# Low halves of the FFN2 weights made by VectorE alone, 1024 columns at once, in place of 704 there and 320 on GpSimd

## The edit

A block of one of the four kinds of FFN2 has its whole low half made by VectorE in one instruction of 1024 columns. The one block in `POOL_ALONE` (`gate2`, tile 0, block 1) stays with GpSimd, so 65 of the 66 blocks change. Waits follow from the tables `LOW_DVE` and `LOW_POOL`: TensorE and the loads no longer wait for GpSimd at these blocks.

```diff
 POOL_ALONE = (("ga", 0, 1), ("pa", 1, 3), ("wo", 0, 1), ("gate2", 0, 1))
 DVE_ALONE = (("ga", 1, 3), ("gate1", 0, 0), ("up1", 0, 0))
+LATE_KINDS = ("gate2", "up2", "last2", "down2")
...
     if block[:3] in POOL_ALONE:
         return 0
+    if kind in LATE_KINDS:
+        return BLK
     return 11 * (BLK // 16) if kind in TOKEN_KINDS else block[3] if kind == "pair" and b else 0
```

## The computation

```python
def swiglu(h, w_gate_up, w_down):
    g, u = jnp.split(h @ w_gate_up, 2, axis=-1)
    return (jax.nn.silu(g) * u) @ w_down

    h = h + 0.5 * swiglu(rmsnorm(h, ffn1_norm[l]), ffn1_w_gate_up[l], ffn1_w_down[l])
    h = h + hybrid_mixer(rmsnorm(h, mix_norm[l]), w_in[l], ...)      # SSD and HGRN2 branches
    h = h + 0.5 * swiglu(rmsnorm(h, ffn2_norm[l]), ffn2_w_gate_up[l], ffn2_w_down[l])
    return rmsnorm(h, final_norm)[:, N_META:]
```

## The kernel as it stood

| | before |
|---|---|
| time, median of 2 runs | 966.67 us (963.44 and 969.9) |
| the profiled execution | 958.45 us, span 956.6 us on core 1 |
| busy, share of the span | TensorE 92%, VectorE 75%, ScalarE 51%, GpSimd 53% |
| core 1, 860 to 900 us (inside FFN2) | TensorE 39.74 us of 40, VectorE 39.94, ScalarE 31.61, GpSimd 40.00; DMA share 0.97, 328 GB/s |
| core 1, 900 to 957 us | TensorE 49.63 us of 57, VectorE 50.52, ScalarE 37.61, GpSimd 46.67; DMA share 0.70, 237 GB/s |
| granted TensorE clock, 860 to 900 and 900 to 957 us | 1.00 and 0.98 |

### Its profile

One profiled execution on the slowest core, in us unless ns is written; L12 is line 12 of the kernel. 1 busy time (PEld: TensorE's weight loads), 2 busy tenths in 40 slices (PEclk: granted clock), 3 DMA queues, 4 the chain that ended last, 5 costly groups with the idle time before them and its releaser, 6 DMA issues. The chain is left out here.

```text
span 956.6 us, 15381 instructions; the slowest of 8 cores (949.2 to 956.6 us)
## 1 busy us (share of the span) xinstructions
PE 883.9 (92%) x5953; PEld 807.3 (84%) x5953; DVE 713.1 (75%) x971; ACT 483.5 (51%) x684; POOL 507.1 (53%) x355
## 2 busy tenths in 40 slices
PE   5898898999899899997989897799999999889997
PEld 5898898989899899996879695589999998667774
DVE  5777777666678675459999899836655567989997
ACT  6434343334334243445633444845656557677775
POOL 0961232332342234424567474946565656779996
PEclk9999999899999899999989799989999999999999
DMA  8411324222232324532624243643222224999993
GB/s 256 139 59 59 108 80 97 75 101 70 99 103 59 105 70 142 165 115 101 219 66 133 69 130 105 204 159 106 88 67 73 82 88 133 302 332 319 338 329 117
DMA packets 37655, 130.64 MB, mean 137 GB/s; under 512 B 4176, under 2 KB 4432, under 8 KB 37456
## 3 DMA queue, kind: packets, MB, share of 16 engines
q1 hardware_dynamic: 37584, 129.66, 42.8%
HBM read 129.12 MB, written 0.52 MB: 136 GB/s over the span
## 5 line engine op out<-in xcount | busy, mean ns | idle before, releaser
L1715 POOL TENSOR_TENSOR wlo<-raw,whi 128x320 fp32r<-128x320 f32 (+4 forms) x227 | 380.9, 1694 | 402.8 <-ACT whi L904 402.7
L904 ACT ACTIVATE whi<-raw 128x1024 fp32r<-128x1024 f32 (+3 forms) x264 | 242.8, 938 | 169.8 <-PE slot L640 98.0
L590 PE MATMUL slot<-x_parts,whi 128*128 128x266 f32 (+2 forms) x1376 | 235.0, 291 | 11.7 <-DVE x_parts L1231 10.2
L1199 DVE TENSOR_TENSOR wlo<-raw,whi 128x704 fp32r<-128x704 f32 (+2 forms) x162 | 194.3, 1239 | 19.1 <-ACT whi L904 18.4
L590 PEld LDWEIGHTS slot<-x_parts,whi 128*128 128x128 f32 (+1 forms) x1376 | 196.3, 189 | 14.2 <-DVE wlo L1199 10.1
L590 PE MATMUL slot<-x_parts,wlo 128*128 128x266 f32 (+2 forms) x688 | 147.5, 288 | 0.0
L590 PEld LDWEIGHTS slot<-x_parts,wlo 128*128 128x128 f32 (+1 forms) x688 | 110.3, 189 | 0.2
L640 PE MATMUL slot<-x_parts,whi 128*128 128x266 f32 x408 | 80.1, 294 | 0.0
L1350 DVE SCALAR_TENSOR_TENSOR ca<-ci,vec,ca 128x532 f32<-128x532 f32 (+1 forms) x64 | 67.9, 1060 | 1.7
L640 PEld LDWEIGHTS slot<-x_parts,whi 128*128 128x128 f32 x408 | 67.2, 198 | 0.0
L659 PE MATMUL slot<-whi,x_parts 128*128 128x512 f32 x160 | 52.2, 431 | 14.4 <-DVE wlo L1199 8.4
(11 more groups left out here) (313 smaller groups left out, 1858.3 us busy)
## 6 DMA issues: line engine op xcount, KB each, us to landing
raw<-w_all SPq DMA_DIRECT2D x198, 512.0 KB, 4.7
raw<-w_core SPq DMA_DIRECT2D x16, 512.0 KB, 3.8
raw<-w_all SPq DMA_DIRECT2D x16, 384.0 KB, 3.6
raw<-w_all SPq DMA_DIRECT2D x16, 320.0 KB, 3.3
h<-x_in SPq DMA_DIRECT2D x8, 266.0 KB, 7.6
row<-rvec SPq DMA_DIRECT2D x1, 2088.0 KB, 12.0
mat<-cmat SPq DMA_DIRECT2D x1, 576.0 KB, 5.9
y_own<-y SPq DMA_DIRECT2D x2, 256.0 KB, 2.2
```

The lines of the kernel that those rows point to most:

```text
L590: mm = pe.matmul(s[0:m, BANK * bank:BANK * bank + c], w[b % RING][:, m * i:m * (i + 1)], x(i, u, u + c), start=(i == 0 and n == 0), stop=( ...
L904: ins = act.activation(whi[b % RING][:, c], src, ACT.Copy)
L1199: ins = dve.tensor_tensor(wlo[b % RING][:, v], src[:, 0:v.stop - v.start], whi[b % RING][:, v].bitcast(F32), sub)
L1715: ins = pool.tensor_tensor(wlo[b % RING][:, v], src[:, v.start - c.start:], whi[b % RING][:, v].bitcast(F32), ALU.subtract)
```

## A guess before measuring

TensorE narrowly becomes FFN2's limit, 11.5 us a pair of tiles against 11.92, with the loads close second. Savings of 5 to 6 us plus perhaps 0.5 us, at most some 7 us, were taken as 5: 961.5 us, range 955 to 968.

## Timing with the edit

New time over old: 0.9952, so close to no change.

The kernel after takes 953.38 us (median of 33 runs, lowest 950.17), the kernel before 959.28 us (median of 32, lowest 954.73). The ratio is 0.9952, 95% interval 0.9928 to 0.9976: faster by 0.48%, 4.6 us, and by 2.3 to 6.9 us with the interval. The profiled executions took 958.45 us before and 951.27 us after.

What follows compares the result with a forecast made beforehand.

Steps and rivals of the forecast that it cites:

- What limited FFN2: FFN2 blocks: GpSimd's 320 columns, 1.5 us without a pause, set the pace; TensorE's six matmuls need 1.38 us.
- That GpSimd's presence slowed VectorE: FFN2 low halves: VectorE's 1.34 us for 704 columns read as slowed by GpSimd's concurrent access.
- VectorE's price for 1024 columns: FFN2 low halves: at most 1.23 us each, eight at most 9.8 us, 11.2 us with VectorE's other instructions.
- the way to a slower kernel that the forecast had named: FFN2: VectorE delays low halves behind outputs and turns, 1.5 to 1.6 us a block; 60 blocks lose 4 us, 971 us.
- The size within FFN2: 59 steady blocks from 861 us save about 0.1 us each, 5 to 6 us; stage start perhaps 0.5 us.
- the cap that the forecast named for it: FFN2 gain at most some 7 us: loads put TensorE's end at 942 to 943 us against 950.5.
- The loads as the second limit: FFN2: DMA over 90% busy until about 938.5 us, 1.5 to 1.6 us a load; last load can't land much sooner.

## Afterwards

### Why the mechanism was right and the time was wrong

The main cause of the outcome: GpSimd and VectorE hold each other up on this instruction, so that the two shares of a low half are made largely one after the other, and taking GpSimd out of the low halves of FFN2 lets VectorE make a whole one in 1.16 us, where the pair needed 1.5 us (1.34 us for VectorE's 704 columns, 1.50 for GpSimd's 320). TensorE's six matmuls for a block take 1.38 us, so the stage went from GpSimd's pace to TensorE's. FFN2 fell from 108.3 to 101.3 us on the median core, and the kernel by 0.48% (0.24 to 0.72%).

**The level, the step that failed.** The forecast of 961.5 us (range 955 to 968) was 5.2 us taken off 966.67 us, the median of two runs of the kernel before. Over 32 runs that kernel takes 959.28 us, 7.4 us less, and its profiled execution had taken 958.45 us. The measured 953.38 us lies below the range for that reason: the difference forecast was 5.2 us, the difference of the medians is 5.9 us and the ratio says 4.6. The same 5.2 us off 959.28 gives 954.1 us, and the measured 5.9 us off 966.67 would have given 960.8 us, inside the range. Two runs 6.5 us apart with a third at 958.45 us beside them gave no ground for a range whose low end, 955, was 3.5 us under the third.

**What limited FFN2, right.** The forecast read that GpSimd ran without a pause at 1.5 us a block and that TensorE needed 1.38 us. After the change 120 matmuls of the down tiles follow each other at 0.229 us (27.47 us), and a pair of gate and up tiles takes 11.45 us in place of 11.92.

**That GpSimd's presence slowed VectorE, right, and shown by runs.** The forecast took VectorE's 1.34 us for 704 columns as lengthened by GpSimd. With unused GpSimd subtractions of 320 columns put beside the new kernel, for which no engine waited, VectorE's 1024 columns went from 1.16 us to 1.65 to 1.79 us, FFN2 from 101.3 to 128.2 us and the kernel to 977.78 us. With half of VectorE's columns left out of the old kernel, and every wait kept, GpSimd's instruction fell from 1.50 to 1.20 us and FFN2 to 101.6 us. Number of instructions is not the cause: with the low half made by VectorE in two instructions of 704 and 320 columns FFN2 took 101.9 us. The Trainium skill (SBUF — State Buffer, "Who interferes with whom") states that a VectorE instruction with two SBUF inputs contends with a GpSimd instruction that reads SBUF. The trace agrees: `raw - whi` has two such inputs, and they slow each other. The same page ("SBUF: two separate sides") calls the shared ports an exclusive lock, which whichever starts first holds for its whole instruction while the other fully blocks. The kernel before shows this almost to the full. Where both engines had been idle and began a shared low half within 0.05 us of each other, 79 times over the eight cores, the first to start kept its own time (0.89 us for VectorE's 704 columns, 0.86 to 0.88 for GpSimd's 320) and the second ended after 1.57 to 1.61 us, whichever of the two it was. One of each kind, core 1:

```profile
783.05 0.89 DVE L1199 TENSOR_TENSOR wlo<-raw,whi 128x704 fp32r<-128x704 f32 x1 [1.15 <-ACT whi L904]
783.09 1.56 POOL L1715 TENSOR_TENSOR wlo<-raw,whi 128x320 fp32r<-128x320 f32 x1 [3.43 <-ACT whi L904]
...
804.91 0.86 POOL L1715 TENSOR_TENSOR wlo<-raw,whi 128x320 fp32r<-128x320 f32 x1 [2.30 <-ACT whi L904]
804.94 1.58 DVE L1199 TENSOR_TENSOR wlo<-raw,whi 128x704 fp32r<-128x704 f32 x1 [1.75 <-ACT whi L904]
```

The second loses 0.70 us of the 0.86 to 0.89 that the first takes, so all but about 0.2 us of the two run one after the other. In steady flow 0.80 us for VectorE's share alone and these 0.70 us make 1.50 us (an estimate from these rows), the pace that GpSimd had.

**VectorE's price for 1024 columns, right.** At most 1.23 us was taken from rows of the first FFN, and a single one takes 1.22 us; back to back they take 1.16. By the Trainium skill (VectorE: DVE Perf Modes, "The TRN2 errata") a float32 `tensor_tensor` takes (N + 151)/0.96 ns; by that figure 704 columns are estimated at 891 ns, 320 at 491 and 1024 at 1224. With the low half made in two instructions the means are 884 and 482 ns, and the trace after has a mean of 1221 ns for 1024 columns, so the traces agree. VectorE did not fall behind with its other work, the way to a slower kernel that the forecast had named: it was busy for 46.95 of the 50 us from 850 to 900 us (core 4), and TensorE for all 50.

**The size within FFN2, a little too large for the steady part, too small at the start.** The forecast was about 0.1 us for each of 59 blocks, 5 to 6 us, before the loads were counted, and 0.5 us at the start of the stage. From the first turn between tiles to the last matmul core 1 went from 81.8 us (868.7 to 950.5) to 77.2 us (862.5 to 939.7), 4.6 us. The 0.1 us did not fit the forecast's own figures for the gate and up tiles, 11.92 against 11.5 us for eight blocks, which is 0.05 us a block; four such pairs gave 0.47 us each, and the last 22 blocks the other 2.7 us, 0.12 each. From the last `wo` output to that first turn it went from 20.5 to 18.4 us, 2.1 us where 0.5 had been put. Before, the chain there ran through VectorE's `y` (1.93 us) and then through a high half (1.06 us) and GpSimd's part of a low half (1.59 us); after, `y` takes 1.44 us and 66 matmuls follow in one piece. The gain of 7 us in the stage equals the cap that the forecast named for it, not the 5 us that it settled on. That is in part luck: the cap was worked out from the loads, and what set the length of the stage in the end was mostly TensorE's pace.

**The loads as the second limit, right in kind.** The forecast said that the last load can't land much sooner and that TensorE's end would be held about 4 us behind it. The last load landed 90.2 us after the stage's start before (core 1), and 90.2 us (core 4) and 91.3 us (core 1) after. On core 4 ScalarE waited for a load at each of the last seven blocks (2.7 us in all), and none of it reached TensorE: the last low half was done at about 940.2 us, and its matmuls began at 941.2 us, so the margin was about 1.0 us. On cores 1 and 7 it did: weight loads waited up to 0.42 us for low halves whose block had come late, and the last 120 matmuls took about 0.5 us longer than on core 4. TensorE ended 4.9 us after the last load on core 4 and 4.3 us after it on core 1. A still faster low half would have had nothing to give.

**What stays open.** The stage gained 7.0 us, alike on all cores, and the slowest core of the profiled executions 7.2 us. The executions in which every core had a granted clock of 0.955 or more have medians of 958.7 us before and 951.4 us after, 7.3 us apart, so the stage's gain is found again in the whole. The ratio over all runs puts it at 4.6 us, and its interval ends at 6.9. The stages ahead of FFN2 were not changed, and their length scatters by 6 to 7 us between cores in either profile. Why the ratio is lower than the other figures is not shown.

### What to carry to other kernels

Before work is shared between VectorE and GpSimd, compare the shared instruction in the trace with the same shape when the other engine is idle. Here the shared piece (704 columns, 1.34 us) was dearer than the whole on one engine (1024 columns, 1.16 us), so the second engine cost more than it brought; where it has to be kept, a small share of it (192 columns) still let the pairs of tiles run at TensorE's pace, and FFN2 took 103.5 us. Take the level of a forecast from all executions at hand, the profiled one too, and see how long loads lie ready before use: that lead, here 6 us, is about all that a faster consumer can take.

### What the runs showed of the hardware

- On two-input float32 subtractions VectorE and GpSimd take turns: of two that began within 0.05 us, the first kept its 0.86 to 0.89 us and the second took 0.70 us longer than alone, 1.57 to 1.61 us.
- In steady flow the delay grows with what GpSimd does: for each low half VectorE lost 0.54 us beside 320 columns before, 0.49 to 0.63 us beside the unused 320, and about 0.31 us (an estimate) beside 192. That is 1.5 to 2.0 ns for each GpSimd column, no fixed price for an instruction.
- GpSimd loses as much or more: its 320 columns took 0.85 us at the least, 1.20 us beside 352 columns of VectorE and 1.50 us beside 704.
- Instructions that work on other buffers do the same harm: the unused subtraction read constants and wrote a dead buffer, and it slowed VectorE as the real one had.
